# The value tiles of a latent attention: from the end of the projection stage to between the scores of the first four units

### What does this kernel compute?

```python
ckv = rmsnorm(ckv_raw, g_kv)
kv = (ckv_all @ w_ukv).reshape(B, ckv_all.shape[1], MLA_HEADS, NOPE_DIM + V_DIM)
k_nope, v = kv[..., :NOPE_DIM], kv[..., NOPE_DIM:]
...
s = (jnp.einsum('bqhd,bkhd->bhqk', qn, k_nope)
     + jnp.einsum('bqhr,bkr->bhqk', qr, k_rope)).astype(jnp.float32) * ATTN_SCALE
p = jax.nn.softmax(s, axis=-1).astype(v.dtype)
return jnp.einsum('bhqk,bkhd->bqhd', p, v)
```

### What was edited?

The value tiles leave the list of stage steps. They are made in the attention instead, three behind the scores of each of units 0 to 3, in banks 6, 7 and 6. ScalarE evicts the first and the third of each three before the unit's exponential, VectorE the second behind the unit's score eviction. The matmuls and evictions themselves are unchanged.

```diff
@@ -107,13 +107,11 @@
                 n += 1
     late = [("pooly", 0, 0), ("pooly", 0, 1)] + [("pool", 1, g) for g in range(4)] + [("pooly", 1, 0), ("pooly", 1, 1)]
     late = prep + late
-    for kt in range(12):
-        steps.append(("v", kt))
+    while late or conv:
         if conv:
             steps.append(conv.pop(0))
-        if late and kt > 0:
+        if late:
             steps.append(late.pop(0))
-    steps += late + conv
 
     pieces = mod_pieces(l)
     out, n, due = [], 0, 0
@@ -404,9 +402,9 @@
                                        slot[:, k * w + off:k * w + off + 256], start=(k == 0), stop=(k == 7))
                 ins.then_inc(sig("pe_win", ("px", l, jp), ("win used", l, li)), 1)
 
-            def small_tile(l, tile):
+            def small_tile(l, tile, bank=None):
                 kind, name = tile[0], (tile[0], l) + tile[1:]
-                b, free = banks.take(name)
+                b, free = banks.take(name, bank=bank)
                 for s, v in at("pe", free):
                     e.wait_ge(s, v)
                 if kind == "v":
@@ -524,6 +522,10 @@
             def attention(l):
                 for s in range(NU):
                     scores(l, s)
+                    if s < 4:
+
+                        for i in range(3):
+                            small_tile(l, ("v", 3 * s + i), bank=6 + i % 2)
                     if s >= 6 and s % 2 == 0:
                         values(l, (s - 6) // 2)
                     if s >= 5 and s % 2 == 1:
@@ -633,13 +635,13 @@
                             e.wait_ge(s, v)
                         e.activation(out=knT[h][:, kb * 512:(kb + 1) * 512], in_=psG[banks.of[name]],
                                      func=AF.Copy).then_inc(sig("a_kn", ("free", name), ("kn out", l, h, kb)), 1)
-                    elif step[0] == "v" and step[1] % 2 == 1:
-                        kt = step[1]
-                        name = ("v", l, kt)
-                        for s, v in at("act", name, ("win used", l, 5)):
-                            e.wait_ge(s, v)
-                        e.activation(out=vtok[:, kt * 512:(kt + 1) * 512], in_=psG[banks.of[name]],
-                                     func=AF.Copy).then_inc(sig("a_v", ("free", name), ("v out", l, kt)), 1)
+
+            def value(l, kt):
+                name = ("v", l, kt)
+                for s, v in at("act", name, ("win used", l, 5)):
+                    e.wait_ge(s, v)
+                e.activation(out=vtok[:, kt * 512:(kt + 1) * 512], in_=psG[banks.of[name]],
+                             func=AF.Copy).then_inc(sig("a_v", ("free", name), ("v out", l, kt)), 1)
 
             def exps(l, u):
 
@@ -660,6 +662,9 @@
 
             def attention(l):
                 for u in range(NU):
+                    if u < 4:
+                        value(l, 3 * u)
+                        value(l, 3 * u + 2)
                     exps(l, u)
                     if u >= 3 and u % 2 == 1 and u < NU - 1:
                         reciprocals(l, (u - 3) // 2)
@@ -847,18 +852,12 @@
 
             def small_tile(l, tile):
                 kind, name = tile[0], (tile[0], l) + tile[1:]
-                if kind == "kn" or (kind == "v" and tile[1] % 2 == 1):
+                if kind == "kn":
                     return
                 ps = psG[banks.of[name]]
                 for s, v in at("dve", name):
                     e.wait_ge(s, v)
-                if kind == "v":
-                    kt = tile[1]
-                    for s, v in at("dve", ("win used", l, 5)):
-                        e.wait_ge(s, v)
-                    e.tensor_copy(out=vtok[:, kt * 512:(kt + 1) * 512], in_=ps).then_inc(
-                        sig("d_small", ("free", name), ("v out", l, kt)), 1)
-                elif kind == "pool":
+                if kind == "pool":
                     _, jh, g = tile
 
                     for s, v in at("dve", ("pooly", l, 0, g // 2) if jh else ("Ofull", l - 1, 15) if l else None):
@@ -916,6 +915,13 @@
                     elif step[0] in ("v", "pool", "pooly", "kn", "qn", "qr"):
                         small_tile(l, step)
 
+            def value(l, kt):
+                name = ("v", l, kt)
+                for s, v in at("dve", name, ("win used", l, 5)):
+                    e.wait_ge(s, v)
+                e.tensor_copy(out=vtok[:, kt * 512:(kt + 1) * 512], in_=psG[banks.of[name]]).then_inc(
+                    sig("d_small", ("free", name), ("v out", l, kt)), 1)
+
             def scores_out(l, u):
 
 
@@ -960,6 +966,8 @@
             def attention(l):
                 for u in range(NU):
                     scores_out(l, u)
+                    if u < 4:
+                        value(l, 3 * u + 1)
                     if u > 2 and u % 2 == 1:
                         reciprocal(l, (u - 3) // 2)
                     if u >= 6 and u % 2 == 0:
```

### What did one profiled run look like?

How to read it: one execution, slowest core, us unless ns; L and a number is a source line. 1 busy time by engine, 2 the same in 40 slices (tenths; PEclk the granted TensorE clock), 3 DMA queues, 4 the chain that set the end, 5 groups by cost and what they waited for, 6 DMA issues and landing times.

```text
span 527.7 us, 8764 instructions; the slowest of 8 cores (513.4 to 527.7 us)
## 1 busy us (share of the span) xinstructions
PE 449.1 (85%) x2756; PEld 231.7 (44%) x2756; DVE 332.9 (63%) x538; ACT 245.9 (47%) x367; POOL 104.5 (20%) x200
## 2 busy tenths in 40 slices
PE   2406999889888759999998999999998899979980
PEld 0103446435443326665553445644442466645430
DVE  2207846338669738999436646458587889983464
ACT  3302665211212627888418757221213788873180
POOL 1800151011414102222502000100302122221003
PEclk9999999979999879999999999999998899998995
DMA  7999999937693999999956756835230899995044
GB/s 204 230 154 174 185 177 192 170 56 108 86 138 47 145 189 172 182 186 192 161 101 109 111 88 106 160 47 81 30 52 1 165 174 179 183 192 68 1 159 160
DMA packets 117644, 70.11 MB, mean 133 GB/s; under 512 B 104268, under 2 KB 104908, under 8 KB 115680
## 3 DMA queue, kind: packets, MB, share of 16 engines
q0 software_dynamic: 11616, 32.79, 40.2%
q1 hardware_dynamic: 105984, 36.77, 35.7%
HBM read 70.33 MB, written 6.82 MB: 146 GB/s over the span
## 4 chain that ended last, share of the span: by engine, by line
PE 61%; DMA 17%; DVE 6%; issue 6%; ACT 4%; SPq 4%; DVEq 1%; POOL 0%; ACTq 0%; POOLq 0%
PE psS L390 15%; DMA mslot<-w_mod 10%; PE psS L520 8%; PE psO L507 8%; PE psS L481 6%; PE psS L486 6%; DMA convfix_s<-convfix 6%; PE psO L390 4%; PE psS L450 3%; DMA work<-work 2%; SPq L1234 2%; PE psS L427 1%; DVE work L925 1%; PE psS L417 1%; PE psS L442 1%
## 5 line engine op out<-in xcount | busy, mean ns | idle before, releaser
L925 DVE TENSOR_SCALAR_CACHE_REDUCE work<-psS 128x1536 f32<-128x1536 f32 x64 | 112.0, 1754 | 22.0 <-ACT work L651 9.7
L390 PE MATMUL psS<-hT,ring 128*128 128x512 bf16 x456 | 106.5, 383 | 0.0
L651 ACT ACTIVATE work<-work,lowest 128x1536 bf16<-128x1536 f32 x52 | 81.5, 1569 | 5.2 <-DMA work<-work 4.1
L481 PE MATMUL psS<-knT,qnT 128*128 128x512 bf16 x192 | 75.7, 394 | 6.3 <-DVE work L925 5.9
L486 PE MATMUL psS<-krall,qrT 68*128 68x512 bf16 x192 | 75.7, 394 | 0.0
L390 PEld LDWEIGHTS psS<-hT,ring 128*128 128x128 bf16 x456 | 44.7, 99 | 54.4 <-issue 2.2
L520 PE MATMUL psS<-mixT,ring 128*128 128x512 bf16 x240 | 54.6, 385 | 2.2 <-DVE work L925 2.1
L507 PE MATMUL psO<-work,hT 128*128 128x256 bf16 x384 | 49.0, 279 | 7.3 <-DMA work<-work 7.3
L507 PEld LDWEIGHTS psO<-work,hT 128*128 128x128 bf16 x384 | 38.2, 100 | 20.3 <-issue 8.8
L1125 POOL TENSOR_TENSOR work<-work,mixT 128x256 f32<-128x256 f32 x32 | 21.5, 671 | 88.7 <-ACT work L658 88.7
L948 DVE SCALAR_TENSOR_TENSOR xT_s<-psS,modT,xT_s 128x512 f32<-128x512 f32 x30 | 22.5, 750 | 25.7 <-PE psS L520 25.7
(11 more groups left out here) (159 smaller groups left out, 664.7 us busy)
## 6 DMA issues: line engine op xcount, KB each, us to landing
ring<-w_in POOLq DMA_DIRECT2D x10, 1024.0 KB, 13.4
mslot<-w_mod POOLq DMA_DIRECT2D x26, 256.0 KB, 9.1
work<-w_mod POOLq DMA_DIRECT2D x22, 256.0 KB, 20.3
xT_s<-xT SPq DMA_DIRECT2D x8, 512.0 KB, 9.6
ring<-w_out POOLq DMA_DIRECT2D x4, 1024.0 KB, 10.5
yT<-xT_s SPq DMA_DIRECT2D x16, 256.0 KB, 2.2
ckvT_out<-work SPq DMA_DIRECT2D x4, 512.0 KB, 11.7
wq<-w_uq POOLq DMA_DIRECT2D x2, 768.0 KB, 36.4
```

The lines of the kernel that those rows point to most:

```text
L390: ins = e.matmul(psG[b], slot[:, k * w + off:k * w + off + 128], hT[:, k, hsl(half)], start=(k == 0), stop=(k == 7))
L481: e.matmul(psG[b], qnT[h][:, t * 128:(t + 1) * 128], knT[h][:, c * 512:(c + 1) * 512], start=True, stop=False)
L651: e.activation(out=prob[u % 5], in_=ssb[u % 2], func=AF.Exp, scale=-1.0, bias=lowest[:, u % 4:u % 4 + 1], accum_out=sums[:, u % 4:u % 4 + ...
L925: e.tensor_scalar(out=ssb[u % 2], in0=psS[u % 2][:, :], scalar1=1.0, scalar2=None, op0=ALU.mult, op1=ALU.min, accum_out=lowest[:, u % 4:u ...
```

### How long did it take before?

| | us |
|---|---|
| median of three runs (lowest, highest) | 528.42 (527.06, 529.63) |
| the profiled execution's own time | 529.31 |
| its span, slowest core | 527.7 |
| busy in it: TensorE matmuls | 449.1 (85%) |
| VectorE | 332.9 (63%) |
| ScalarE | 245.9 (47%) |
| matmuls of the value tiles, L417 (a count) | 48, 24 a layer |

### What happened to the run time?

Slower: a run takes 1.5% more time than it did.

The changed kernel took 536.15 us (median of four runs, 535.33 to 537.94), the kernel before 528.42 us beside it (527.06 to 529.63): a ratio of 1.0152 (95% interval 1.0106 to 1.0198), about 8 us slower. The forecast was 527.0 us.

What follows compares the result with a forecast made beforehand. The prediction took TensorE to bound most of the attention, so only the first product's start counted. From 528.4 us it took 2.5 us off for the first layer and added 1.0 for the second: about 527.0 us, range 521.0 to 532.5.

Steps and rivals of the forecast that it cites:

- TensorE bounds the later attention: Over most of the attention TensorE is the bound, busy for all of 22.40 us in the later stretch.
- The cycle: ScalarE in units 1 to 3: two evictions, an exponential and a wait on TensorE, 3.6 us per unit against 2.2 before.
- the round trip through TensorE: Between ScalarE's two evictions in a unit, as the third tile takes the first's bank: about 0.85 us, an estimate.
- The first product of the second layer: Second layer's first product of probabilities and values: 18.8 us after the first score eviction, against 13.1 us before.
- The shorter stage: Projection stage's tail on VectorE shrinks: first score eviction starts 3.3 us sooner in the first layer, 4.7 us in the second.
- Of 3.3 us plus 0.6 us I keep 2.5 us: First layer: gain kept, with the first transposes running free and later ones meeting the delayed loads: 2.5 us.
- the longer fill: From first score eviction to first product in the attention: 5.7 us longer, 18.8 us in all.
- the transposes' wait: First layer's first product had waited 6.53 us for a transposing DMA behind weight loads; the first transposes would now run free.
- The second layer: Second layer's balance: fill longer by 5.7 us, projection tail shorter by 4.7 us, so 1.0 us slower.
- The way named as the strongest to be slower: First layer: delayed weight loads starve the fourth and later transposes, turning its gain into a 3 us loss, 532 us.

### Why was the prediction wrong?

The main cause of the 8 us is a loop that the value tiles, three to a unit, close between TensorE and ScalarE in the attention's first units: TensorE, in program order, can't make the third value tile before ScalarE has emptied the bank of the first, and ScalarE can't take the exponential before it has evicted the third. That cycle is 3.47 us per unit once it runs, where a unit took 2.2 us before, and the first two units are slower still (3.9 and 5.3 us from one score eviction to the next, 1.7 and 3.3 before). The two layers' fills, the stretches from the first to the tenth score eviction, grow by about 6 us (with the next layer's loads out of the way in both kernels) and 7 us, against 3.9 and 3.6 us that the shorter projection stages give. With the third tile in another bank alone, nothing else changed, the time fell from 1.0152 to 1.0035 of the kernel before, and the second layer's fill by 3.3 us. With two tiles to a unit, each in a bank of its own, it fell to 0.9946. The Trainium skill, "PSUM — Partial Sum Buffer", section "Summary: rules for kernel authors", says, for reading PSUM while a matmul runs, to target a different bank and to guard by semaphore per bank. What such a guard cost here is in the trace: TensorE was idle for 1.68 us ahead of one third tile in the bank of the first, and 0.70 us ahead of the next.

- That TensorE bounds the later attention was right: behind the fill it is busy for the whole of 44.00 us, and the stretch from the tenth to the last score eviction is 46.5 us in both layers, as it was within 0.3 us.
- The cycle was forecast at 3.6 us per unit and measured at 3.47, the round trip through TensorE in it, an estimate given without its rows, at 0.85 and measured at 0.83 us of idle ScalarE. The first product of the second layer was put 18.8 us behind the first score eviction and came after 19.1 us on the slowest core, 19.4 in the mean.
- The shorter stage was forecast at 3.3 us (first layer) and 4.7 us (second), and measured at 3.9 and 3.6 us in the mean of the cores. The 1.1 us less in the second layer isn't explained; TensorE, idle while VectorE empties the pooling tiles, runs the first scores at half its clock there, but did so before as well, for a shorter time (below).
- The step that failed is "Of 3.3 us plus 0.6 us I keep 2.5 us", for the first layer: the longer fill was to hide behind the transposes' wait that was there before, and the loads, sent later, were to cost only the 1.4 us between 3.9 and 2.5. On the slowest core the first half held: the first product came 4.1 us sooner. The price of the loads didn't: they were sent at 184.90 us instead of 172.03, the second product waited 6.12 us, and by the tenth score eviction the core was 2.0 us late, 6.1 us lost behind the first product. The overlap didn't hold on the other cores either: the old first product stood 19.4 us behind the first eviction on the slowest core but 17.1 us in the mean, and the wait came on top of the longer fill. With the loads moved to the layer's end the changed kernel's first fill was 26.4 us, with them in their place 35.4, so they cost 9.0 us. In the mean the first layer lost 5.4 us (9.3 less 3.9) where 2.5 us were to be gained.
- The second layer was to lose 1.0 us and lost 3.5 (7.1 less 3.6), as the first product before came 12.3 us behind the first eviction in the mean and not the 13.1 of the slowest core, the new one 0.6 us later than forecast, and the stage gave 1.1 us less.
- The way named as the strongest to be slower, later loads that starve the fourth and later transposes, happened. It was priced at a loss of 3 us in the first layer, 532 us in all with the second layer's 1.0; the first layer lost 5.4 and the second 3.5.

With the same loads moved behind the layer's end the first layer's fill fell from 35.4 to 26.4 us in the changed kernel and from 26.1 to 20.3 us in the kernel before, so the loads alone don't explain the change: with late loads in both, the changed kernel was still slower by 1.15%, 6.1 us. The Trainium skill, "DMA: Bandwidth & Descriptors", section "Queues, rings and completion order", says that each DMA engine goes round the queues that have work, one packet at a time; that fits a transpose that held its queue for 7.12 us beside the loads and one for 1.44 us without them, though no run here tells the order of the packets.

Not tried: the third tile's other bank, or two tiles per unit, together with the late loads; nor ScalarE taking the exponential ahead of the third tile, with the bank as it is.

### What carries over to other kernels?

Moving work under a phase that looks idle is only free if it doesn't close a loop between two engines that run in order: a bank that is used twice within one step puts an eviction and its handover into that step's period. Giving the repeated tile another bank took 1.5% slower to 0.35%; spreading the same twelve tiles two to a step, each in a bank of its own and shared evenly by two engines, made it 0.5% faster. Before counting on a gain, see also which transfers wait for the work that is moved, and price a wait on all cores rather than on the slowest.

### What did the runs show of the hardware?

The granted clock fell where TensorE had waited. Ahead of the second layer's scores it stood idle for 3.14 us until VectorE had emptied a pooling tile; the windows of the changed kernel (us, PE busy, PE's granted clock, DMA share, GB/s) show half the clock, the 1.2 GHz level, for the stretch in which the first scores and value tiles run:

```profile
403.00:406.00 3.00, 3.00 (x9) 0.50 0.04 8
```

The score matmuls start 0.43 us apart there, against 0.22 us at full clock. The change didn't bring this: in the kernel before TensorE had waited too, for at most 0.81 us at a time, and ran its last value tiles and first scores at the same level:

```profile
400.00:403.00 3.00, 3.00 (x8) 0.50 0.02 5
```

But it lasts longer now. In the last 8 us ahead of the second layer's first score eviction and in the fill behind it, the cores have 8.5 us at the lower level in the mean, and had 4.3 us before. What that costs was not tried by itself. Not explained: from the last score eviction to the end a core takes either about 53.6 or about 55.3 us, with 11.1 to 12.6 or 14.5 to 15.9 us of it at the lower clock (worked out from the granted clock of that stretch). All eight cores of the changed kernel took the longer, two of the kernel before; that is 1.3 us of the means in the table, and no run here says why.
